# A hybrid attention layer: prompt attention moved right behind the sample lists, with other products between its heads

**Profile.** One profiled execution on the slowest core, in us unless ns is written; L12 is line 12 of the kernel. 1 busy time (PEld: TensorE's weight loads), 2 busy tenths in 40 slices (PEclk: granted clock), 3 DMA queues, 4 the chain that ended last, 5 costly groups with the idle time before them and its releaser, 6 DMA issues. The chain is left out here.

```text
span 1451.2 us, 17475 instructions
## 1 busy us (share of the span) xinstructions
PE 1294.6 (89%) x7043; PEld 996.4 (69%) x7043; DVE 753.9 (52%) x1721; ACT 265.1 (18%) x509; POOL 196.7 (14%) x210
## 2 busy tenths in 40 slices
PE   4989999987988898986498899999999999999997
PEld 2466674334765777865343453788999999998996
DVE  3312234898889889546785220313666666662220
ACT  2121223110001000110221221013222222232111
POOL 0010000003000120035667504000000000000111
PEclk9999995999898899998577959999999999999998
DMA  5042420022031010227768505250133333322331
GB/s 168 29 152 85 145 72 1 8 74 100 0 117 59 0 30 16 88 67 213 236 211 275 145 0 174 68 145 0 37 84 86 87 87 88 88 80 75 96 97 43
DMA packets 106859, 131.54 MB, mean 91 GB/s; under 512 B 8062, under 2 KB 75926, under 8 KB 105605
## 3 DMA queue, kind: packets, MB, share of 16 engines
q1 hardware_dynamic: 90278, 76.47, 17.4%
q0 software_dynamic: 14384, 48.62, 10.9%
q10 hardware_dynamic: 2117, 5.34, 1.2%
HBM read 124.86 MB, written 5.54 MB: 90 GB/s over the span
## 5 line engine op out<-in xcount | busy, mean ns | idle before, releaser
L658 PE MATMUL G<-xnT,wring 128*128 128x280 f32 x768 | 198.8, 419 | 12.3 <-DVE gluT L1311 12.3
L1098 PE MATMUL G<-xnH,whi 128*128 128x274 f32 x704 | 205.2, 291 | 0.7 <-DVE aext L1580 0.7
L1099 PE MATMUL G<-xnL,whi 128*128 128x274 f32 x704 | 203.5, 289 | 0.0
L1100 PE MATMUL G<-xnH,wlo 128*128 128x274 f32 x704 | 202.9, 288 | 0.0
L658 PEld LDWEIGHTS G<-xnT,wring 128*128 128x128 f32 x768 | 150.7, 199 | 49.1 <-DVE gluT L1311 12.6
L650 PE MATMUL G<-wring,xnT 128*128 128x512 f32 (+3 forms) x400 | 154.7, 542 | 0.7 <-ACT srel L1718 0.7
L1099 PEld LDWEIGHTS G<-xnL,whi 128*128 128x128 f32 x704 | 133.4, 189 | 0.1
L1098 PEld LDWEIGHTS G<-xnH,whi 128*128 128x128 f32 x704 | 132.4, 188 | 1.0 <-issue 0.9
L1100 PEld LDWEIGHTS G<-xnH,wlo 128*128 128x128 f32 x704 | 133.1, 189 | 0.0
L1541 DVE TENSOR_TENSOR wlo<-wraw,whi 128x2048 fp32r<-128x2048 f32 (+1 forms) x38 | 76.4, 2011 | 94.0 <-ACT whi L1848 93.3
L650 PEld LDWEIGHTS G<-wring,xnT 128*128 128x128 f32 (+1 forms) x400 | 65.5, 182 | 75.4 <-issue 74.4
(11 more groups left out here) (359 smaller groups left out, 1939.2 us busy)
## 6 DMA issues: line engine op xcount, KB each, us to landing
wraw<-in_w_up_dram SPq DMA_DIRECT2D x44, 512.0 KB, 5.1
wring<-in_w_in_dram SPq DMA_DIRECT2D x10, 2048.0 KB, 8.3
wraw<-in_w_down_dram SPq DMA_DIRECT2D x16, 704.0 KB, 4.6
qB<-scr_q SPq DMA_DIRECT2D x32, 256.0 KB
wring<-in_w_o_dram SPq DMA_DIRECT2D x2, 2048.0 KB, 8.0
toep<-scr_toep ACTq DMA_DIRECT2D x1, 2432.0 KB
wring<-in_w_a_out_dram SPq DMA_DIRECT2D x1, 2048.0 KB, 7.8
wring<-in_w_b_out_dram SPq DMA_DIRECT2D x1, 2048.0 KB
```

The costliest lines, as they stand in the source:

```text
L658: last = pe.matmul(out[:, i, 0:b - a], w[:, j, c:c + P], x[:, j, a:b], start=(j == 0), stop=(j == k - 1))
L1098: pe.matmul(out, w_hi, x_hi, start=start, stop=False)
L1099: pe.matmul(out, w_hi, x_lo, start=False, stop=False)
L1100: return pe.matmul(out, w_lo, x_hi, start=False, stop=stop)
```

**Timings so far.**

| | us |
|---|---|
| time, median of 3 | 1456.25 (1455.32 to 1457.11) |
| profiled execution, its own time | 1453.05 |
| its span | 1451.2 |
| TensorE busy | 1294.6 (89%) |
| VectorE busy | 753.9 (52%) |
| ScalarE busy | 265.1 (18%) |
| GpSimd busy | 196.7 (14%) |
| mean granted TensorE clock | 0.922 |

**Reference program.**

```python
a_in, q, k, v, qi, ki, wi, ga, gb = split_in(rms_norm(x) @ w_in)
glu = a_in[..., :512] * sigmoid(a_in[..., 512:])
h = layer_norm(causal_dwconv(concat(conv_past, glu), conv_w, conv_b))   # 31 taps, 512 channels
y_a = silu(h) @ w_a_out
idx = top_k(indexer scores of qi, wi, ki)          # prompt: 132 keys of 528; sample: 256 of 4100
o = sparse_attention(q, k[idx], v[idx], rel_bias)  # 8 heads of 64; sample keys and values are rows of a paged cache
y_b = o @ w_b_out
x = x + (sigmoid(ga) * y_a + sigmoid(gb) * y_b) @ w_o
x = x + (silu(dwconv3(a_up)) * b_up) @ w_down      # a_up, b_up = rms_norm(x) @ w_up
```

**Patch.**

- The prompt heads come right behind the sample lists and the convolution on TensorE. The eight gb products stand behind heads 0, 2, ... 14, the two sums of the layer norm behind heads 30 and 32, five ya products behind heads 35 to 39, three after them.
- TensorE takes three conv chunks, VectorE one, whose 31 taps are spread over heads 0 to 28.
- VectorE takes eight key products ahead of the first head; the others follow at 4/3 a head. Key and query rows have three buffers each, values six and later three more; value sums go by fours in another order of tokens.
- The stored conv states are turned between conv taps and not behind them.
- At the start the identity, the norm rows and the first weights are loaded first, in two halves with a semaphore each; conv columns and bias rows are computed after the first products.
- Buffers move accordingly.

```diff
     pr = [q(f"pr{i}", [P, T]) for i in range(2)]
     pT = q("pT", [P, NT, P])
-    hotk = [q("hotk0", [P, GROUP, TOP_K + NS])]
-    psnew = q("psnew", [NS, P])
+    toep = q("toep", [P, N_HEADS, TOEP])
+    lnew = Place(region(NS * N_HEADS * 4), NS * N_HEADS * 4)("lnew", [NS, 2 * P])
...
-    PE_CONV = 2
+    PE_CONV = 3
...
     products += [(k, c) for c in range(KC) for k in ("a", "g")]
-    products += [("ga", n) for n in range(4, KM)] + [("cv", c) for c in range(PE_CONV)] + [(k, n) for k in ("gb", "ya") for n in range(KM)]
-    products += [("at", a) for a in range(NT * N_HEADS)]
+    products += [("ga", n) for n in range(4, KM)] + [("cv", c) for c in range(PE_CONV)]
+    ATTEND = NT * N_HEADS
+    FILL = {2 * n: ("gb", n) for n in range(KM)}
+    FILL.update({30: ("ln", 0), 32: ("ln", 1)})
+    FILL.update({35 + n: ("ya", n) for n in range(5)})
+    products += [("at", 0), ("at", 1)]
+    for a in range(ATTEND):
+        products += [("at", a + 2)] if a + 2 < ATTEND else []
+        products += [FILL[a]] if a in FILL else []
+    products += [("ya", n) for n in range(5, KM)]
     products += [(k, n) for k in ("yb", "wo") for n in range(KM)]
...
-    AT_HOT, AT_BIAS = {2: 0, 12: 1}, {4: 0, 28: 1}
-    AT_LOGITS, AT_PROBS, AT_VALUES, AT_OUT = {8: 0, 32: 1}, {9: 0, 33: 1}, {11 + i: i for i in range(16)}, {27: 0}
-    AT_VALUES.update({35 + i: 16 + i for i in range(5)})
+    AT_HOT, AT_BIAS, AT_LOGITS = {10: 0, 14: 1}, {12: 0, 26: 1}, {13: 0, 26: 1}
+    AT_WEIGHTS, AT_PROBS, AT_OUT = {14: 0, 27: 1}, {17: 0, 28: 1}, {25: 0, 36: 1}
+    AT_QUADS = {18: 0, 20: 1, 22: 2, 24: 3, 29: 4, 31: 5, 33: 6, 35: 7}
+    TAPS = (KC - PE_CONV) * CONV_W
+
+    def keys_by(a):
+
+        return max(8, min(NS, 4 * (a + 1) // 3))
+
+    def taps_by(a):
+
+        return min(TAPS, TAPS * (a + 1) // 29)
+
+    def value_token(i):
+
+        return 16 * (i // 16) + 4 * (i % 4) + i % 16 // 4
...
-            return vsel[i % 4], s_vsel[i % 4], 32 * (i // 4 + 1)
-        if i % 8 < 4:
-            return vsel[i % 4], s_vsel[i % 4], 32 * (4 + (i - 16) // 8 + 1)
-        return ksel[i % 4], s_ksel[i % 4], 32 * (NS // 4 + (i - 16) // 8 + 1)
-
+        at, turns = i % 6, i // 6
+        if at >= 3 and turns >= 3:
+            at -= 3
+            return ksel[at], s_ksel[at], 32 * (len(range(at, NS, 3)) + turns - 2)
...
-        sp.dma_start(pack[:, :], IN["c_pack"]).then_inc(s_pack, 16)
-        for dst, src in ((rows_norm[0:1, :], IN["g_attn_norm"]), (rows_norm[1:2, :], IN["g_ffn_norm"]),
-                         (rows_conv[0:CONV_W, :], IN["conv_w"][0]), (rows_conv[31:32, :], IN["conv_b"]),
+        sp.dma_start(pack[:, 0:P], IN["c_pack"][:, 0:P]).then_inc(s_ident, 16)
+        for i, name in enumerate(("g_attn_norm", "g_ffn_norm")):
+            sp.dma_start(rows_norm[i:i + 1, :], IN[name]).then_inc(s_norm, 16)
+        for half in range(2):
+            ks = slice(half * KM // 2, (half + 1) * KM // 2)
+            sp.dma_start(ring(0, KM, 512)[:, ks, :], w_in[:, ks, COL_QI:COL_QI + 512]).then_inc(s_qi[half], 16)
+        for r in range(2, NT):
+            for p0, n, src in x_rows(r):
+                sp.dma_start(xnat[p0:p0 + n, r, :], src).then_inc(s_x[r], 16)
+        sp.dma_start(pack[:, P:], IN["c_pack"][:, P:]).then_inc(s_pack, 16)
...
+            def query_rows(t):
+                if t >= 3:
+                    sp.wait_ge(S["qk_done"], t - 2)
+                sp.dma_start(qB[t % 3][:, :], bass.AP(scr_q.tensor, t * 512, [[0, P], [1, 512]])).then_inc(s_qb[t % 3], 16)
+
+            if name == "gb1":
...
-                sp.wait_ge(S["new_used"], 2)
+                sp.wait_ge(S["toep_scr"], 16)
+                sp.dma_start(toep[:, :, :], bass.AP(scr_toep.tensor, 0, [[1, P], [TOEP + P - 1, N_HEADS], [1, TOEP]])).then_inc(S["toep_loaded"], 16)
+                sp.wait_ge(S["st_done"], 2 * KC)
+                freed(sp, ("a", KC - 1))
+                for t in range(3):
+                    query_rows(t)
+                ready(sp, ("cv", PE_CONV - 1))
+            if name == "ya":
+
+                for t in range(3, NS):
+                    query_rows(t)
+                sp.wait_ge(S["hotk_used"], 2)
+                sp.wait_ge(S["grp_pt"], 2)
+                sp.wait_ge(S["ov_ready"], 1)
+            if name == "yb":
+
+                sp.wait_ge(S["pv_used"], 18)
...
+        def weight_cols():
+
+            pe.wait_ge(s_pack, 16)
+            pe.wait_ge(s_rows, 128)
...
+        def state_turn(i):
+
+            a, b, _ = CONV_ROWS[i]
+            if i >= 1:
+                pe.wait_ge(S["cvo_done"], i)
+            for c in range(KC):
+                last = pe.transpose(TB[0:b - a, 0, c * P:(c + 1) * P], gluT[:, c, a:b], ident)
+            last.then_inc(S["cvo_ready"], 1)
+
         pe.wait_ge(S["st_done"], 2 * KC)
         freed(pe, ("a", KC - 1))
+        state_turn(0)
         conv_taps(8)
...
-
-        pe.wait_ge(S["st_done"], 2 * KC)
-        freed(pe, ("a", KC - 1))
-        for i, (a, b, _) in enumerate(CONV_ROWS):
...
+        def fill(key):
+
+            kind, n = key
+            if kind == "gb":
+                transposed(key, KM, 512, (n % 4) * P, xnT)
+            elif kind == "ln":
+                norm_sums(n)
+            else:
...
-        def values_sum(i):
-
-            g, il = i // 16, i % 16
-            if il == 0:
+        def values_quad(n):
+
+            g = n // 4
+            if n % 4 == 0:
                 pe.wait_ge(S["grp_ptd"], g + 1)
                 pe.matmul(UB[:, 1, :], psnew[:, :], vnat[0:NS, 0, :], start=True, stop=False, skip_group_check=True).then_inc(S["new_used"], 1)
-            buf, arrived, count = value_buffer(i)
-            pe.wait_ge(arrived, count)
-            at = 32 * (il // 4)
+            four = range(4 * n, 4 * n + 4)
+            for i in four:
+                _, arrived, count = value_buffer(i)
+                pe.wait_ge(arrived, count)
             for c in range(2):
...
-            if a in AT_VALUES:
-                values_sum(AT_VALUES[a])
+            if a in AT_QUADS:
+                values_quad(AT_QUADS[a])
             if a in AT_OUT:
                 group_out(AT_OUT[a])
+            if a in FILL:
+                fill(FILL[a])
         turn_out(NT - 1)
-        for i in range(1 + max(AT_VALUES.values()), NS):
-            values_sum(i)
-        group_out(1)
+        for n in range(5, KM):
+            fill(("ya", n))
...
-        dve.wait_ge(S["st_done"], 2 * KC)
-        for i in range((KC - PE_CONV) * CONV_W):
+        def conv_tap(i):
...
-        ready(dve, ("ya", KM - 1))
         for i in range(2):
-            step(dve.memset(pr[i][:, 0:NS], 0.0), S["pr_clear"])
+            step(dve.memset(pr[i][:, 0:NS], 0.0), S["at_clear"])
+        dve.wait_ge(S["st_done"], 2 * KC)
+        for i in range(8):
+            key_product(i)
         dve.wait_ge(S["toep_loaded"], 16)
         at_max(0)
-        for a in range(NT * N_HEADS):
-            if a + 1 < NT * N_HEADS:
+        for a in range(ATTEND):
+            if a + 1 < ATTEND:
                 at_max(a + 1)
             if a % N_HEADS == 0 and a:
                 at_out(a // N_HEADS - 1)
-            if a + EARLY_KEYS < NS:
-                key_product(a + EARLY_KEYS)
+            kind, n = FILL[a - 1] if a - 1 in FILL else (None, 0)
+            if kind == "ln":
+                norm_take(n)
+            if kind == "ya":
+                branch_take(n)
+            if a == 16:
+                ready(dve, ("gb", KM - 1))
+                step(dve.memset(psT[:, :, :, :], 0.0), S["at_clear"])
+            for i in range(taps_by(a - 1), taps_by(a)):
+                conv_tap(i)
+            for i in range(keys_by(a - 1), keys_by(a)):
+                key_product(i)
             if a in AT_HOT:
                 hot_buckets(AT_HOT[a])
             if a in AT_LOGITS:
                 group_max(AT_LOGITS[a])
-            if a in AT_PROBS:
-                group_prob(AT_PROBS[a])
+            if a in AT_WEIGHTS:
+                group_prob(AT_WEIGHTS[a])
             if a in AT_OUT:
                 group_out(AT_OUT[a])
+        branch_take(4)
         at_out(NT - 1)
-        group_out(1)
+        for n in range(5, KM):
+            branch_take(n)
...
+            kind, n = FILL[a - 1] if a - 1 in FILL else (None, 0)
+            if kind == "gb":
+                gate(kind, n)
...
         def keys(i):
-            if i == 2:
-
-                ready(pool, ("gb", KM - 1))
-            if i >= 4:
-                pool.wait_ge(S["qk_done"], i - 3)
+            if i >= 3:
+                pool.wait_ge(S["qk_done"], i - 2)
             if i % DEC_SEQ == 0:
                 pool.wait_ge(S["list_ready"], i // DEC_SEQ + 1)
-            gather(k_rows, ksel[i % 4], s_ksel[i % 4], i)
+            gather(k_rows, ksel[i % 3], s_ksel[i % 3], i)
 
         def values(i):
-            if 20 <= i < 24:
+            if i == 0:
+                ready(pool, ("gb", KM - 1))
+            if i == 21:
```

(153 more changed lines are left out.)

158 lines of the change are left out of this document (74 added, 84 removed).

**Effect.** The kernel now needs 2.1% more time.

The changed kernel took 1489.91 us (median of 9, 1481.76 to 1496.0) against 1457.16 us for the kernel before, measured again beside it (median of 10): a ratio of 1.0209 with a 95% interval of 1.0182 to 1.0236. It is slower by 2.1%. The predicted 1416 us and the range up to 1442 us both missed it, and the direction was wrong.

A forecast was written before the change was run, and what follows sets the result against it. The prediction took TensorE to bound the kernel wherever it is fed, with gaps and a low clock from 580 to 943 us. It summed 1456 - 35 (heads' stretch) - 5 (start) = 1416 us, range 1388 to 1442.

The forecast's parts named there:

- the added chunk costs 35 us: Conv stage on TensorE: 31 added taps of six records each, 186 records, cost 35 us, from 148 records in 30.9 us.
- 293 us of full-speed work: TensorE, last sample lists to first w_o product: 258 us of busy time times clock, with the added 35 us chunk.
- 363 us of time: Kernel before, from 580 us (last sample lists) to 943 us (first w_o product), where the order of work leaves gaps.
- the other 70 us: Same stretch: at most 70 us to win; half taken as lost to waits and low clock, a gain of 35 us.
- eight key products on VectorE run beside the added chunk: Ahead of the heads: VectorE does eight key products while TensorE runs the added conv chunk.
- VectorE and TensorE wait for each other in the first 24 heads: First 24 heads: VectorE's load near 5 us a head, close to TensorE's with gb fillers, so they often wait.
- the start gives 5 us: Kernel start: TensorE waits 18.3 us for late small loads; identity and norms first should give 5 us.
- The strongest way to the other side: Heads bound by VectorE's chain and late value gathers; fillers stretch them, 35 us not hidden, about 1465 us; slower: 0.06.
- The chance of 0.06 for slower: Whole kernel: probability 0.06 of slower, against 0.91 for faster by over 0.2% and 0.03 for within 0.2%.

**Why the prediction was wrong.**

The main cause: the third conv chunk, given to TensorE, stands in series there, and nothing behind it could start sooner for it. TensorE was full while it ran (63.95 of 64 us), and VectorE, which had been relieved, was busy 12.4 us. With that chunk alone back on VectorE the kernel took 28 us less, at a ratio of 1.0016 to the kernel before in place of 1.0209. The forecast had counted the chunk; what it had wrong is the gain to set against it, point by point:

- That the added chunk costs 35 us was right: 33.5 us, by the kernel with it back on VectorE. By the dates of the changed kernel 35.0 us were added there, with the turning of the conv states among them.
- The step that failed: the forecast set 293 us of full-speed work, the chunk included, against 363 us of time, called the other 70 us the most that could be won, and took half of them as the gain. None came back. The stretch from the end of the conv products to w_o took 385.8 us after 382.6 before, and the chunk stands ahead of it. TensorE's idle time in it grew by 30.8 us (62.3 to 93.1), which ate the 27.6 us by which its busy time fell. Busy time times clock gives a lower bound of a stage, not a forecast of it; half of the slack was taken without tracing who waits for whom in the new order.
- The forecast let eight key products on VectorE run beside the added chunk. Three did, at 565 to 574 us. The first waited for its gathered rows, which GpSimd asked for only behind the diagonals of the last chunk (at 560.3 us); the fourth waited 25.9 us for a query row, whose transfer SyncE issued only behind the end of the conv products and a 2 MB load. The other five came ahead of head 0 and TensorE was idle for 25.3 us. With the rows issued ahead of that load the kernel took 16 us less. With the chunk back on VectorE and no key product ahead of the heads it took 50 us less, 1432.1 us, a ratio of 0.9868 to the kernel before.
- That last kernel also parts the change: everything but the chunk and the early key products is together a gain of 1.3% (0.6 to 2.1%), about 19 us; those two turned it into a loss of 2.1%. Even there the fillers between the heads did not close the gaps: TensorE's idle time from the conv products to w_o was 73.8 us, against 62.3 before the change. Its busy time was 32.7 us less. The gain is no larger than what the sums by fours were worth (22 us), so no run shows that moving the heads gains anything by itself.
- The forecast had VectorE and TensorE wait for each other in the first 24 heads: half right. In heads 0 to 14 (618 to 740 us) TensorE had the gb products between them and was busy 102 of 122 us, with VectorE busy 63. The fillers were used up there. In the heads of 740 to 800 us, where gathers of keys and of values meet, none was left, and TensorE was busy 30.2 of 60 us at a clock of 0.59. Without value gathers past the sixth token it was busy 44.5 us there, and the kernel took 15 us less (by 12 us uncertain); with gathers of 16 rows in place of 128 it took 15 us more, so the bytes were not the limit.
- Not foreseen: sums by fours into different rows of PSUM overlap. They took 27.7 us of busy time off (65.9 to 38.2 us). With the old order of tokens the kernel took 22 us more. Without this gain the change would have lost more than it did.
- That the start gives 5 us: right in size in the profiled execution, 5.0 us at the first indexer score of the prompt, in part by luck. In the six other kernels profiled with the same start it was 1.7 to 5.1 us. The first projection started 16.2 us earlier, and most of that was lost again. Small products worth 5.4 us of TensorE moved behind it, and the products below, the same work in both kernels, ran at a clock of 1.00 before and at about half of it after, 5.6 us longer (first before, then after):

```profile
75.78 6.71 PE L650 MATMUL G<-wring,xnT 128*128 128x72 f32 x64
```

```profile
64.47 12.34 PE L699 MATMUL G<-wring,xnT 128*128 128x72 f32 x64
```

What follows in the changed kernel, with the clock as the third number from the right (TensorE's busy us is the second number after the window):

```profile
70.00:80.00 10.00, 8.56 (x43) 7.17 (x42) 0.92 (x4) 1.88 (x10) 2.23 (x5) 0.50 0.21 58
80.00:90.00 10.00, 7.63 (x24) 5.17 (x25) 0.00 (x0) 2.89 (x5) 1.97 (x3) 0.57 0.50 177
```

The strongest way to the other side was said to be 1465 us, by heads that fillers only stretch, with the 35 us of the chunk not hidden. By the forecast's own terms that case adds up to 1456 + 35 - 5 = 1486 us and not to 1465; 1489.9 were measured. Its condition came true, but in part ahead of the heads, where the forecast had put free overlap. The chance of 0.06 for slower was too low for a change that adds 35 us of certain work to the busiest engine against a gain taken as half of a bound.

Open: why 16-row gathers made the kernel slower; how much of the low clock from 740 to 860 us follows from the gaps in it, since no run took the gaps away alone; and what moving the heads is worth without the sums by fours.

**What to carry to other kernels.**

The slack of a stage, its time less busy time times clock, is only the ceiling of what a reordering can win. Before taking a share of it, follow each queue in program order up to the first instruction of the new critical stage: here a row of 256 KB was issued behind a load that waited for the very work it was to overlap. Moving work to the engine that is full paid nothing here, since the engine relieved was not what the next stage waited for. And the fillers were used up ahead of the heads in which the gathers left gaps; that they would gain more there is a guess that no run tested.

**What the runs showed of the hardware.**

- Products of 32 output rows each, written to four different groups of 32 rows of PSUM and issued in turn, overlap almost fully: 16 records took 3.64 us at a granted clock of 0.50, and in the kernel where all went to the same rows four records took 3.62 us at the same clock. A whole group of 16 took 9.35 us there, but over a clock that rose from 0.50 to 1.00, so 9.35 against 3.64 understates it. The Trainium skill, "TensorE: Matmul & The Clock Gate", section "Why this matters for your kernels", says that products with few output rows run at once when their outputs lie in different groups of 32 partitions, and gives a factor of 2.38 for three of them. The traces agree that they overlap, and show nearly four for four.
- A gather costs GpSimd nearly the same for 16 rows as for 128: 854 against 947 ns, with 0.30 us between two.
- TensorE full by its busy time is not TensorE at full clock. In the changed kernel it was busy 10.0 of 10 us from 60 to 70 us at a clock of 0.74, behind 20.0 of 20 us at 0.98, and then had 0.50 from 70 to 80 us. What ran from 64.5 us on were 64 products of only 72 columns, in 12.3 us; but in the kernel before the same 64 took 6.7 us at a clock of 1.00, so these products alone did not set it, and what did is not shown. From 800 to 860 us it was busy 56.8 of 60 us at 0.64.
